# Around two feed-forwards: the order of a row's load, the gating of sums, the operand mixture and the first sum

**Profiler page.** One profiled execution on the slowest core, in us unless ns is written; L12 is line 12 of the kernel. 1 busy time (PEld: TensorE's weight loads), 2 busy tenths in 40 slices (PEclk: granted clock), 3 DMA queues, 4 the chain that ended last, 5 costly groups with the idle time before them and its releaser, 6 DMA issues.

```text
span 2356.3 us, 30205 instructions
## 1 busy us (share of the span) xinstructions
PE 2269.5 (96%) x10524; PEld 1813.5 (77%) x10524; DVE 1364.7 (58%) x1739; ACT 1096.2 (47%) x1367; POOL 1023.6 (43%) x493
## 2 busy tenths in 40 slices
PE   6999988999999999999989999999999999999987
PEld 3577746787888888888868887878888888888866
DVE  4376777985545444444475998564444554554355
ACT  3233465455444444444435444544444444444444
POOL 1101030036666677766671000046777666666820
PEclk9999999999999999999999999999999999999999
DMA  9999895855666566666646565666666556666554
GB/s 391 414 363 372 333 375 196 308 205 174 194 198 199 190 193 189 195 195 195 194 145 216 177 187 163 204 195 192 191 192 196 194 190 195 195 196 197 160 190 149
DMA packets 131564, 518.22 MB, mean 220 GB/s; under 512 B 14496, under 2 KB 20256, under 8 KB 118304
## 3 DMA queue, kind: packets, MB, share of 16 engines
q1 hardware_dynamic: 121552, 449.11, 57.7%
q0 software_dynamic: 9216, 67.11, 7.0%
q10 hardware_dynamic: 720, 0.99, 0.1%
HBM read 512.96 MB, written 4.19 MB: 219 GB/s over the span
## 4 chain that ended last, share of the span: by engine, by line
PE 77%; DVE 5%; ACT 1%; issue 1%; POOL 0%; DMA 0%; DVEq 0%; SPq 0%; ACTq 0%
PE ps L2208 53%; PE ps L2373 20%; PE ps L2196 1%; DVE w_lo L1696 1%; PE ps L2342 1%; DVE x L1553 1%; PE ps L2632 0%; DVE ungated L1552 0%; POOL w_lo L1140 0%; ACT w_hi L802 0%; DMA raw<-in_w_ple_gate 0%; DVE fm_lo L1671 0%; ACT fm_hi L822 0%; DVE short L1292 0%; PE ps L2087 0%
## 5 line engine op out<-in xcount | busy, mean ns | idle before, releaser
L802 ACT ACTIVATE w_hi<-raw 128x1024 fp32r<-128x1024 f32 (+1 forms) x498 | 521.4, 1054 | 610.1 <-PE ps L2373 275.2
L1140 POOL TENSOR_TENSOR w_lo<-raw,w_hi 128x1024 fp32r<-128x1024 f32 x208 | 530.6, 2573 | 576.3 <-DVE sum_w_lo L1500 390.8
L1140 POOL TENSOR_TENSOR w_lo<-raw,w_hi_more 128x1024 fp32r<-128x1024 f32 x181 | 438.4, 2444 | 200.0 <-ACT w_hi_more L802 199.6
L802 ACT ACTIVATE w_hi_more<-raw 128x1024 fp32r<-128x1024 f32 x264 | 276.8, 1058 | 306.7 <-DMA raw<-in_w_down 135.7
L2208 PE MATMUL ps<-w_lo,fm_hi 128*128 128x512 f32 x1040 | 404.9, 389 | 0.0
L1696 DVE TENSOR_TENSOR w_lo<-raw,w_hi 128x1024 fp32r<-128x1024 f32 (+1 forms) x230 | 280.1, 1227 | 154.3 <-ACT w_hi L802 151.2
L2373 PE MATMUL ps<-w_lo,fm_hi 128*128 128x512 f32 (+1 forms) x896 | 347.8, 388 | 0.0
L2373 PE MATMUL ps<-w_hi,fm_hi 128*128 128x512 f32 (+1 forms) x840 | 332.2, 396 | 12.7 <-POOL w_lo L1140 8.9
L2373 PE MATMUL ps<-w_hi,fm_lo 128*128 128x512 f32 (+1 forms) x840 | 325.6, 388 | 0.0
L2208 PE MATMUL ps<-w_lo,hid_hi 128*128 128x512 f32 x640 | 249.0, 389 | 0.0
L2208 PEld LDWEIGHTS ps<-w_lo,fm_hi 128*128 128x128 f32 x1040 | 195.2, 188 | 40.9
(11 more groups left out here) (366 smaller groups left out, 3669.0 us busy)
## 6 DMA issues: line engine op xcount, KB each, us to landing
raw<-in_w_gate SPq DMA_DIRECT2D x176, 512.0 KB, 3.6
raw<-in_w_up SPq DMA_DIRECT2D x176, 512.0 KB, 3.6
raw<-in_w_down SPq DMA_DIRECT2D x176, 512.0 KB, 3.5
ada_raw<-in_w_ada POOLq DMA_DIRECT2D x64, 1024.0 KB, 10.8
raw<-in_w_in SPq DMA_DIRECT2D x120, 512.0 KB, 4.3
raw<-in_w_out SPq DMA_DIRECT2D x64, 512.0 KB, 3.5
ada_raw<-in_w_ada SPq DMA_DIRECT2D x16, 1024.0 KB, 9.7
ada_raw<-in_w_gate SPq DMA_DIRECT2D x16, 1024.0 KB, 6.0
```

The costliest lines, as they stand in the source:

```text
L802: act.activation(hi_tile(like)[:, :, 0:width], raw[:, slot, :, 0:width], ACT.Copy).then_inc(hi_ready, 1)
L1140: pool.tensor_tensor(w_lo[:, slot, :, 0:width], raw[:, slot, :, 0:width], hi_tile(like)[:, :, 0:width], ALU.subtract).then_inc(lo_ready, 1)
```

**Starting point.**

| what | value |
|---|---|
| median of 3 runs | 2362.42 us (2361.02 to 2368.48) |
| the profiled execution | 2358.06 us, span 2356.3 us |
| TensorE (PE) busy | 2269.5 us, 96% of the span |
| VectorE (DVE) busy | 1364.7 us, 58% |
| ScalarE (ACT) busy | 1096.2 us, 47% |
| GpSimd (POOL) busy | 1023.6 us, 43% |
| chain that ended last | PE 77%, DVE 5%, ACT 1%, issue 1% |
| granted TensorE clock, mean | 0.994 |
| memory | 219 GB/s over the span |

**Reference program.**

```python
# first block (attention and the modulation rows left out)
h2 = rms_norm(x, g_norm2[l]) * (1 + sc2) + sh2
ffn = (jax.nn.silu(h2 @ w_gate[l]) * (h2 @ w_up[l])) @ w_down[l]
x = x + gt2 * ffn
...
# second block (mixers left out)
y = _rms(h, norm_ffn_g[i])
h = h + (jax.nn.silu(y @ w_gate[i]) * (y @ w_up[i])) @ w_down[i]
y = _rms(h, norm_ple_g[i])
h = h + jax.nn.sigmoid(y @ w_ple_gate[i]) * (p[i] @ w_ple_proj[i])
...
return _rms(h, final_norm_g)
```

**Modification.** The load of the row `final_g` goes from ahead of the last gate's first pieces to behind its first eight. In the first feed-forward `settle` runs in step 10 (`step_body` with `last`), on the sums up to step 9, and step 10's own four results are gated one by one as the last ones are (`gated_add`). At the start of both feed-forwards ScalarE takes one more piece and then the first tanh ahead of the high part of the mixture, VectorE takes the first silu ahead of the mixture's low part and starts `forms(0)` before the first hidden tile, and the memset of `ungated` comes behind `forms(0)`.

```diff
@@ -430,6 +430,9 @@
                             sp.dma_start(sgu_rows[:, :, :], io["sgu_w_2"].rearrange("h t s -> t h s")).then_inc(block2_landed, 16)
                             sp.dma_start(pool_w[:, :, :], io["pool_w_2"].rearrange("g c d -> c g d")).then_inc(block2_landed, 16)
                             sp.dma_start(pool_m[:, :, :, :], io["pool_m"].rearrange("(t p) w s -> p t w s", p=P)).then_inc(block2_landed, 16)
+                        if name == "ple_g" and (n, j) == (1, 0):
+                            sp.wait_ge(pieces_used, FIRST["ple_g"])
+                            sp.dma_start(final_g[:, :], bass.AP(io["final_norm_g_2"].tensor, 0, [[0, P], [1, D]])).then_inc(final_landed, 16)
                         piece(p, p % RAW, view, j, u)
 
             units("in2", io["w_in_2"], IN2_ORDER)
@@ -443,8 +446,6 @@
                 sp.wait_ge(emb_spilled, 16)
                 sp.dma_start(emb[:, :, :], emb_kept).then_inc(emb_landed, 16)
             sp_ffn(sp, piece, "ffn2", io["w_gate_2"], io["w_up_2"], io["w_down_2"], before_ffn2)
-            sp.wait_ge(pieces_used, FIRST["ffn2"] + FFN_PIECES)
-            sp.dma_start(final_g[:, :], bass.AP(io["final_norm_g_2"].tensor, 0, [[0, P], [1, D]])).then_inc(final_landed, 16)
             units("ple_g", io["w_ple_gate_2"], range(4))
             out = io["out"].rearrange("b (t p) d -> p (b t) d", p=P)
 
@@ -760,14 +761,15 @@
                 split_body(i, a, 24, (M_B21, M_C3))
                 sum_hi(i, 2, 4)
 
-            splits(f + AHEAD + 2 if done else f + 2 * AHEAD, f + UP + AHEAD)
-            act.wait_ge(mixed_raw, 2 if done else 1)
-            act.activation(mixed_hi[:, :, :, :], mixed_tiles[:, :, :, :], ACT.Copy).then_inc(mixed_hi_ready, 1)
+            splits(f + AHEAD + 2 if done else f + 2 * AHEAD, f + UP + AHEAD + 1)
             if done:
                 act.wait_ge(rstd_ready, 4)
             act.wait_ge(pieces_used, f + 8)
             gate_tanh(0, ps[:, 0:2, :])
-            splits(f + UP + AHEAD, a)
+            splits(f + UP + AHEAD + 1, f + UP + AHEAD + 3)
+            act.wait_ge(mixed_raw, 2 if done else 1)
+            act.activation(mixed_hi[:, :, :, :], mixed_tiles[:, :, :, :], ACT.Copy).then_inc(mixed_hi_ready, 1)
+            splits(f + UP + AHEAD + 3, a)
             forms(0)
             with act.Fori(0, FFN_STEPS - 2) as i:
                 split_body(i, a, 24, range(LOW_FIRST, 14))
@@ -1419,6 +1421,9 @@
                 dve.tensor_tensor(mixed_tiles[:, 3, :, :], full[:, 0:2, first], full[:, 0:2, second], ALU.subtract)
                 link(dve.tensor_tensor(mixed_tiles[:, 0, :, :], mixed_tiles[:, 2, :, :], full[:, 2:4, first], ALU.add))
                 dve.sem_inc(mixed_raw, 1)
+
+            def mixed_rest():
+
                 dve.wait_ge(mixed_hi_ready, 2 if done else 1)
                 dve.tensor_tensor(mixed_lo[:, :, :, :], mixed_tiles[:, :, :, :], mixed_hi[:, :, :, :], ALU.subtract).then_inc(mixed_lo_ready, 1)
 
@@ -1438,6 +1443,9 @@
                 dve.scalar_tensor_tensor(silu_t[:, :, :], silu_t[:, :, :], 1.0, ps[:, 0:2, :], ALU.add, ALU.mult).then_inc(silu_step, 1)
                 dve.wait_ge(silu_step, done + 1)
                 dve.sem_inc(gate_read, 1)
+
+            def hidden_first():
+
                 dve.wait_ge(pieces_used, a)
                 if done:
                     dve.wait_ge(hidden_turned, done)
@@ -1505,7 +1513,7 @@
             def summed(i, n):
                 dve.wait_ge(form_summed, i * 4 + 4 * before + n)
 
-            def forms(i, adds=None):
+            def forms(i, first=None, adds=None):
 
                 if adds:
                     adds(2)
@@ -1517,6 +1525,8 @@
                 if adds:
                     adds(3)
                 low(i, M_C1)
+                if first:
+                    first()
                 landed(i, M_B22)
                 dve.tensor_tensor(piece_raw(M_V), piece_raw(M_V), piece_raw(M_B22), ALU.add).then_inc(form_summed, 1)
                 summed(i, 1)
@@ -1548,58 +1558,67 @@
             def settle(d):
 
                 cols = slice(d * NW, (d + 1) * NW)
-                dve.wait_ge(down_read, LEAD + (FFN_STEPS - 2) * 4 + d + 1)
+                dve.wait_ge(down_read, LEAD + (FFN_STEPS - 3) * 4 + d + 1)
                 link(dve.tensor_tensor(ungated[:, :, cols], ungated[:, :, cols], gate2[:, cols].unsqueeze(1).to_broadcast([P, TT, NW]), ALU.mult))
                 link(dve.tensor_tensor(x[:, :, cols], x[:, :, cols], ungated[:, :, cols], ALU.add))
 
-            def add_last(d, end):
-
-                m = 4 * (done + FFN_STEPS - 1) + d
-                dve.wait_ge(pieces_used, end)
-                cols, b = slice(d * NW, (d + 1) * NW), 2 * ((d + 1) % 2)
+            def gated_add(d, b, n, m):
+
+                cols = slice(d * NW, (d + 1) * NW)
                 if not done:
                     for t in range(TT):
                         last = dve.tensor_tensor(ps[:, b + t, :], ps[:, b + t, :], gate2[:, cols], ALU.mult)
                     last.then_inc(gated, 1)
-                    dve.wait_ge(gated, d + 1)
+                    dve.wait_ge(gated, n)
                 dve.wait_ge(down_read, LEAD + m - 3)
                 for t in range(TT):
                     last = dve.tensor_tensor(x[:, t, cols], ps[:, b + t, :], x[:, t, cols], ALU.add)
                 last.then_inc(down_read, 1)
+
+            def add_gated(i, d):
+
+                dve.wait_ge(pieces_used, i * 24 + a + 18 + 2 * d)
+                gated_add(d, 4 + 2 * (d % 2), d + 1, i * 4 + 4 * done + d)
+
+            def add_last(d, end):
+
+                m = 4 * (done + FFN_STEPS - 1) + d
+                dve.wait_ge(pieces_used, end)
+                gated_add(d, 2 * ((d + 1) % 2), 4 + d + 1, m)
                 dve.wait_ge(down_read, LEAD + m + 1)
                 dve.sem_inc(x_cols, 1)
 
-            def step_body(i):
+            def step_body(i, last=False):
 
                 drain_forms(i)
                 hidden_lo(i + done + 1)
+                if last:
+                    settle(0)
+                    settle(1)
                 gate_sums(i)
                 silu(i)
+                if last:
+                    settle(2)
+                    settle(3)
                 up_sums(i)
-                add_step(i, 0)
-                add_step(i, 1)
+                for d in (0, 1):
+                    (add_gated if last else add_step)(i, d)
 
             mix_operands()
+            silu_first()
+            mixed_rest()
+            forms(0, hidden_first)
             if not done:
                 dve.wait_ge(emb_spilled, 16)
                 link(dve.memset(ungated[:, :, :], 0.0))
-            silu_first()
-            forms(0)
             with dve.Fori(0, FFN_STEPS - 2) as i:
                 step_body(i)
-                forms(i + 1, lambda d: add_step(i, d))
+                forms(i + 1, adds=lambda d: add_step(i, d))
             i = FFN_STEPS - 2
-            step_body(i)
+            step_body(i, last=not done)
             hidden_lo(i + done + 2, last_hi, last_lo, 0)
-            if not done:
-                settle(0)
-            add_step(i, 2)
-            if not done:
-                settle(1)
-            add_step(i, 3)
-            if not done:
-                settle(2)
-                settle(3)
+            for d in (2, 3):
+                (add_step if done else add_gated)(i, d)
             p = a + 24 * (FFN_STEPS - 1)
             for d in range(4):
                 add_last(d, p + 2 * d + 2)
```

**Forecast.** TensorE, busy for 96% of the span, was taken to bound the kernel, so only its waits could give time back. Gains of about 10, net 6 and 6 us sum to 22 us, giving 2340 us, range 2332 to 2350.

**After the run.** Change in run time: -1.2%.

The kernel after the change takes 2334.95 us (median, 2332.57 to 2339.35) against 2361.72 us before in the same comparison (2359.21 to 2368.48): ratio 0.9883, 95% interval 0.9861 to 0.9906, so 22 to 33 us faster. Its profiled execution took 2332.57 us with a span of 2330.8 us, 25.5 us less than the span before.

The account below looks back on a forecast made before the run.

Parts of the forecast that it names:

- The row's load, forecast 10 us: Last gate, 2245 to 2255 us: pieces come in during the last down products; idle 8.9 us and some slower clock go.
- The feared return: Last gate: row's late landing holds VectorE's low parts as long as its load did; in the 2370 us rival, slower 0.02.
- The settling, forecast 12 us back less 5 to 6 lost: First feed-forward's end, 1201 to 1224 us: 8.7 us idle and 3 to 4 of clock saved, 5 to 6 lost; net 6.
- the forecast's price of 3.3 us each: Settling's new place, an iteration earlier: each multiply or add takes 3.3 us, eight of them up to 26 us.
- The starts, forecast 6 of 7.2 us: Both feed-forwards' starts: TensorE idles 2.6, 1.75, 1.0 and 1.9 us; earlier splits and sums give back 6 us.

Follow-up runs that it names:

- the first four experiments: Beside the kernel before (2363.80 us): row's load alone moved, 2350.48; its wait kept, 2361.72; settling alone, 2355.36; kernel after with settlings behind gate sums, 2339.57 us.

**Why the prediction was right.**

The forecast was 2340 us, by three gains of 10, 6 and 6 us; measured were 2334.95 us, and in the traces 10.65, 7.71 and 7.63 us. The main cause of the gain is that TensorE, with the same 10524 matmuls, waits less in six stretches: at the last gate, at the settling's old place, and twice at each feed-forward's start. The largest net gain, 10.65 us, comes from SyncE's wait, which no longer stands ahead of the last gate's pieces. Before, SyncE issued the row and the gate's first eight pieces only at 2245 us, and TensorE waited 8.86 us for the first low part made from them:

```profile
2244.72 0.33 SPq L447 DMA_DIRECT2D final_g<-in_final_norm_g  x1
2245.10 16.94 SPq L493 DMA_DIRECT2D raw<-in_w_ple_gate  x8
...
2254.43 0.76 PE L2373 MATMUL ps<-w_hi,fm_hi 128*128 128x512 f32 x1 [8.86 <-POOL w_lo L1140]
```

After, the same pieces are issued from 2214 us on, during the last down products, and the wait is gone:

```profile
2214.39 22.09 SPq L494 DMA_DIRECT2D raw<-in_w_ple_gate  x8
```

- **The row's load, forecast 10 us: 10.65.** SyncE held a wait for the last down product ahead of the row's load, and so ahead of every piece of the last gate. With only the load and its wait moved, the stretch ahead of the gate's run (from the second turned block of its operand to its first unbroken run of matmuls) fell from 24.38 to 13.74 us and the kernel took 2350.48 us against 2363.80. With the load moved and the wait left, it took 2361.72 us, and the stretch 23.05. So it was the wait and not the row's 1 MB. The forecast added the slower clock behind the gap (0.79) to the idle 8.9 us, rightly: the first 24 matmuls behind it took 7.25 us and take 5.46 now, and 8.9 alone would have been short. The feared return, VectorE held up by the later row, did not come: the row landed 5.6 us after its issue at 2236.5 us and was first read at 2258.7, and the first of VectorE's low parts in the gate waited 0.26 us, for ScalarE.
- **The settling, forecast 12 us back less 5 to 6 lost: 12.47 less 4.76.** TensorE won the first behind step 10's last hidden tile, where the settling stood, and lost the second between step 10's two hidden tiles, where it stands now. The gain was read from the trace of before; the loss was taken, by judgement, from up to 26 us of VectorE's work, with no sum of what the step had to spare, so that it came as near as it did is in part luck. The eight operations, at the forecast's price of 3.3 us each, took 22.9 us in their new place: one ran in 1.2 us while GpSimd was idle, and one in 1.8 us, which began when a GpSimd instruction had 0.7 us left. The way of the loss was as put: the settlings stood ahead of the gate sums, ScalarE's tanh waited 9.93 us, the splits behind it came late, and TensorE waited five times for GpSimd's low parts. Without the settlings the stretch between the two hidden tiles took 30.82 us, as before the change (30.85), against 35.61 with them, so the loss is theirs alone.
- **What the forecast left open: whether another place in the step would do.** One other place did not: with the four settlings behind the gate sums the tanh was on time, but the hidden tile was late, TensorE idled 6.12 us at a stretch instead of 3.3 us in five pieces, the mean clock of the next 19 us was 0.73, and the kernel took 2339.57 us. So the tanh's delay is the way that the loss took and not its whole cause: in neither order had VectorE 23 to 27 us to spare ahead of the hidden tile. Settlings behind the hidden tile, or spread to both sides of it, were not tried.
- **The starts, forecast 6 of 7.2 us: 7.63.** The forecast counted the waits alone. Of these 5.7 us went, and 0.6 and 0.9 us were left; the other 1.9 us of the gain were in the busy time, most of it the first two matmuls behind each wait, which started 0.27 us late in all. The size is not sharp: in single traces feed-forward 1's start took 1.5 us longer than before with the same code, feed-forward 2's 2.3 us, and with the new order 0.5 to 0.6 and 0.8 to 1.7 us of wait were left. With the new order of splits, tanh and mixture alone, feed-forward 1's start, from its last operand block to its first hidden tile, took 65.65 us (68.55 before, 63.93 with the earlier sums too): the order ended the first gap, and the sums' place made the second.
- **The sum.** 22 us were forecast and 25.5 us show in the spans; the ratio's interval says 22 to 33. Each of the three parts came out somewhat above its forecast.

The 3.3 us deserve rows of their own, from the kernel after. The first is an add of the settling while GpSimd is idle, the second one beside GpSimd, the third three of GpSimd's low parts at that time; the last two are GpSimd's next low parts and, beside them, VectorE's add with one operand in PSUM (`ps`):

```profile
1166.22 1.23 DVE L1563 TENSOR_TENSOR x<-x,ungated 128x1024 f32<-128x1024 f32 x1
...
1174.53 3.30 DVE L1563 TENSOR_TENSOR x<-x,ungated 128x1024 f32<-128x1024 f32 x1
1176.71 10.04 POOL L1142 TENSOR_TENSOR w_lo<-raw,w_hi_more 128x1024 fp32r<-128x1024 f32 x3
...
1186.70 5.75 POOL L1142 TENSOR_TENSOR w_lo<-raw,w_hi 128x1024 fp32r<-128x1024 f32 x2
1189.07 1.29 DVE L1575 TENSOR_TENSOR x<-ps,x 128x512 f32<-128x512 f32 x2
```

Beside GpSimd's low parts, VectorE's multiplies and adds on 128x1024 operands, both in SBUF, started every 3.3 us, and so did GpSimd's operations; without the other engine the same sizes took 1.2 and 2.4 us. The two took turns: a multiply that began 0.7 us before a GpSimd operation ended took 1.76 us and ended 1.1 us after it, and GpSimd's next one, begun 1.1 us before the multiply ended, took 3.37 us and ended 2.25 us after that. One turn of each makes the 3.3 us. VectorE's operations with one operand in PSUM kept their 0.65 us per 128x512 beside GpSimd. The Trainium skill, page "SBUF — State Buffer", section "Who interferes with whom", says that a VectorE instruction with two SBUF inputs contends with a GpSimd instruction that reads SBUF, and one with at most one SBUF input, outside the two-port modes, does not; the trace agrees in both, with 3.3 against 1.2 us and with the unchanged 0.65 us. The Trainium skill, page "SBUF — State Buffer", section "SBUF: two separate sides", says that whichever of the two starts first holds the shared ports for its whole instruction; the turns of 1.1 and 2.25 us agree with it, and both engines' recorded times grow, as each waits for the other.

**What to carry to other kernels.**

A wait in an in-order queue holds everything written behind it: look at what stands after a wait for the end of a stage, above all in the engine that issues loads, and put what needs that wait behind what does not. When work is moved off a gap into a busy loop, price it at what it costs beside the engine that runs there, add up what one iteration has to spare ahead of the next hand-over, and expect part of the gain back as a loss there. And cut two traces at the same transposes or other landmarks of the program: most stretches compared in this way repeated within 0.3 us, while the times of whole runs were several us apart. Some were 0.5 to 2.3 us longer in single traces with the same code, so look also at which waits are in a stretch, and not only at its length.

**What the runs showed of the hardware that was not expected.**

- One idle time of 6.12 us cost TensorE more than five short ones. Five waits of 2.04 us at most, 3.3 us in all, left the granted clock at 1.00 (2.4 GHz) from 1150 to 1190 us; behind the one of 6.12 us it was 0.50 (1.2 GHz) from 1191 to 1198 us and 1.00 again from 1199 on, and 48 matmuls took 13.84 us instead of 10.92.
- A short wait is not always free. Behind the same wait of 2.5 to 2.6 us at feed-forward 1's start the clock stayed at 1.00 in the trace before (535 to 551 us); in the run with the row's load alone moved, with the same code there, it was 0.79 from 540 to 548 us, and the start took 70.09 us instead of 68.55.
- The restart behind one and the same wait differs between executions. With a wait of 8.8 to 8.9 us ahead of the last gate, its first 24 matmuls took 7.25, 7.79 and 8.09 us in three traces; with 6.5 us, in one trace, 8.30; without a wait 5.46.
- The stage ahead of the feed-forwards, with the same code in all kernels, ended between 505.9 and 511.0 us in the eight traces. That is part of the runs' spread; the mean granted clock goes with it too, from 0.995 in the fastest to 0.988 in the slowest of the kernel before's 21 runs beside the first four experiments (2357.49 and 2368.16 us).
